# A reordered set of seams in a two-block transformer kernel on one Trainium2 core

## What was changed

Nine entries, each at one seam. (1) The turn of the last q block is behind the first k block, on TensorE and ScalarE. (2) In the differential attention VectorE does the low parts of the step before between the output and the scores of the present step, and no longer at the end of the step. (3) The turns of the rotated ckv columns lag by two blocks. (4) In the second half of the output projection a block plans at most 2 new units at its last token block and not 4, and VectorE's last split there is behind the last addition. (5) The loads up to the first two steps of the dilated attention are asked for ahead of a wait for the k projection. (6) The four squared tiles of the dilated output are added up by VectorE in three additions, and TensorE sums over rows with 8 matmuls instead of 32. (7) The first block of v rows is loaded earlier, into another place (`T3`). (8) In the mixer's second output half no units are planned at the last token block, and the loads up to its second token block (before: up to the end of the first half) are asked for ahead of a wait for low parts. (9) In the first `up` ScalarE and VectorE run both their `mix_line` steps behind the first half (before: one behind each of two), and TensorE has its second one in the middle of the second half's matmuls.

```diff
...
-def pe_tokens(pe, key, n, t, us, waits, last, emptied, later=()):
+def pe_tokens(pe, key, n, t, us, waits, last, emptied, later=(), units=4):
     for _ in pe_tokens_steps(pe, key, n, t, us, waits, last, emptied, later):
         pass
-    W.pump(key, times=4 if last else 1)
-
-def pe_half(pe, key, unit, m, s_, last, waits=()):
+    W.pump(key, times=units if last else 1)
+
+def pe_half(pe, key, unit, m, s_, last, waits=(), amid=None):
...
         i = pe.mm(Bk[b][0:m, :], lo, AH[:, k, tok], False, k == 7)
+        if amid and k == 3:
+            amid()
     i.then_inc(*mm_done(*key))
...
             output(q, *unit(name, q), Bk[at(name, "o", q)], stat((name, "r", q), 2))
+        if name == "diff" and s:
+            W.lo(dve, (name, s - 1))
         if s < n:
...
             output(q, *unit(name, q), Bk[at(name, "o", q)], stat((name, "r", q), 2))
-        if s < n + 3:
+        if name != "diff":
             W.lo(dve, (name, s))
...
 GW, GB = MASK[:, 0:512], MASK[:, 512:1024]
-VT = AF[:, 4096:8192].rearrange("p (t d) -> p t d", t=8)
+VT8 = AF[:, 4096:8192].rearrange("p (t d) -> p t d", t=8)
+
+def VT(t):
+
+    return VT8[:, t, :] if t else T3[:, 512:1024]
+
 half = [AF[:, 512 * k:512 * k + 512] for k in (*range(8), *range(16, 32))]
...
             turn_rope(("q", t - 1), rot_qk[0], t - 1)
-    turn_rope(("q", 7), rot_qk[0], 7)
     allb.ids, allb.i = list(range(8)), -1
...
         pe_tokens(pe, ("k", t), 512, t, us, [], t == 7, rot_sin["k", t])
-        if t:
-            turn_rope(("k", t - 1), rot_qk[0], t - 1)
+        turn_rope(*((("k", t - 1), rot_qk[0], t - 1) if t else (("q", 7), rot_qk[0], 7)))
     us = W.take4(pe, "v")
...
         pe_tokens(pe, ("ckv", t), 320, t, us, [], t == 7, rot_sin["kr", t])
-        if t:
-            turn_kr(t - 1)
+        if t > 1:
+            turn_kr(t - 2)
...
             pe_tokens(pe, key, 512, t, us, [], t == 7, out_act[key])
-            if kind == 0 and t == 0:
-                turn_kr(7)
+            if kind == 0 and t < 2:
+                turn_kr(6 + t)
             elif 3 <= t < 7:
...
         for t in range(8):
-            pe_tokens(pe, ("out", c, t), 512, t, us, [], t == 7, out_dve["out", c, t])
+            pe_tokens(pe, ("out", c, t), 512, t, us, [], t == 7, out_dve["out", c, t], units=2 if c else 4)
             if c == 1:
...
     for t in range(8):
-        pe_tokens(pe, ("mixout", 1, t), 512, t, us, [], t == 7, out_act["mixout", 1, t])
+        pe_tokens(pe, ("mixout", 1, t), 512, t, us, [], t == 7, out_act["mixout", 1, t], units=0)
         mix_line()
...
             for j in range(2):
-                free[pe_half(pe, ("up", g, j, s_), ws[j], 128, s_, s_ == 1)] = [relu_out[g, j, s_]]
-                if g == 0 and s_ == 0:
+                amid = mix_line if g == s_ == 0 and j == 1 else None
+                free[pe_half(pe, ("up", g, j, s_), ws[j], 128, s_, s_ == 1, amid=amid)] = [relu_out[g, j, s_]]
+                if g == s_ == j == 0:
                     mix_line()
...
         b = bank["mix", "ss"] = allb.next()
-        wait_all(pe, free[b] + [ms_sum["mixa", p] for p in range(4)] + [load["hsel"]])
+        wait_all(pe, free[b] + [ms_mean["mixa", "squares"], load["hsel"]])
         for t in range(8):
-            for p in range(4):
-                m = pe.mm(Bk[b][:, 2 * t:2 * t + 2], mix_sq[p][:, 128 * t:128 * t + 128], hsel, p == 0, p == 3)
+            m = pe.mm(Bk[b][:, 2 * t:2 * t + 2], mix_sq[0][:, 128 * t:128 * t + 128], hsel, True, True)
         m.then_inc(*mm_done("mix", "ss"))
...
         yield
-        wait_pair(b, [load["vt", t // 2]])
-        straight(b, lambda c, q, j: (Xb[z][lo(c), lo(4 * q + j)], VT[lo(c), t, lo(2 * j + q)])).then_inc(*pr_pe("xv", t))
+        wait_pair(b, [load["vt", t // 2 if t else "first"]])
+        straight(b, lambda c, q, j: (Xb[z][lo(c), lo(4 * q + j)], VT(t)[lo(c), lo(2 * j + q)])).then_inc(*pr_pe("xv", t))
         emptied(b, pr_act["xv", t])
...
                 for q in range(2):
-                    m = pe.mm(Bk[4][lo(q), lo(4 + j)], KH[z][lo(c), lo(2 * j + q)], VT[lo(c), t, lo(2 * j + q)], False, True)
+                    m = pe.mm(Bk[4][lo(q), lo(4 + j)], KH[z][lo(c), lo(2 * j + q)], VT(t)[lo(c), lo(2 * j + q)], False, True)
             m.then_inc(*ch_pe("D", n))
...
                     q = c ^ k
-                    pe.mm(Bk[6][lo(c), lo(4 * q + j)], AK[z][lo(c), lo(4 * q + j)], VT[lo(c), t, lo(2 * j + q)], True, False)
+                    pe.mm(Bk[6][lo(c), lo(4 * q + j)], AK[z][lo(c), lo(4 * q + j)], VT(t)[lo(c), lo(2 * j + q)], True, False)
                 for c in range(2):
...
             turn_out(("q", t - 1), qT3, t - 1, [scaled["h", 3]], -0.125)
-    turn_out(("q", 7), qT3, 7, scale=-0.125)
     act.wait_ge(*lam_dve["prod"])
...
             turn_out(("k", t - 1), kT3, t - 1)
+        else:
+            turn_out(("q", 7), qT3, 7, scale=-0.125)
     W.hi(act, "v")
...
         act.act(jsq[:, 0:256], Bk[at("ckv", t)][:, 0:256], ACT.Square, acc=stat("ssk", 8)[:, t:t + 1]).then_inc(*out_act("ckv", t))
-        if t:
-            turn_kr(act, t - 1)
+        if t > 1:
+            turn_kr(act, t - 2)
     W.hi(act, ("g", 1, 0))
...
             spill(("g", 1, kind, t), ACT.Copy)
-            if kind == 0 and t == 0:
-                turn_kr(act, 7)
+            if kind == 0 and t < 2:
+                turn_kr(act, 6 + t)
     for h in range(4):
...
                 W.hi(act, key)
-                if g == 0 and s_ == 0:
+                if g == s_ == j == 0:
+                    mix_line()
                     mix_line()
...
         for t in range(8):
-            W.lo(dve, ("out", c, t))
+            if (c, t) != (1, 7):
+                W.lo(dve, ("out", c, t))
             dst = X1[:, t, 512 * c:512 * c + 512]
...
             dve.tt(dst, Bk[at("out", c, t)], dst, ALU.add).then_inc(*out_dve("out", c, t))
+            if (c, t) == (1, 7):
+                W.lo(dve, ("out", c, t))
             if c == 1:
...
                 W.lo(dve, key)
-                if g == 0 and s_ == 0:
+                if g == s_ == j == 0:
+                    mix_line()
                     mix_line()
...
     dve.wait_ge(*zero_dve["less"])
+
+    for p in (0, 2):
+        wait_all(dve, [ms_sum["mixa", p], ms_sum["mixa", p + 1]])
+        dve.tt(mix_sq[p], mix_sq[p], mix_sq[p + 1], ALU.add).then_inc(*ms_mean("mixa", "pair", p))
+    wait_all(dve, [ms_mean["mixa", "pair", 2]])
+    dve.tt(mix_sq[0], mix_sq[0], mix_sq[2], ALU.add).then_inc(*ms_mean("mixa", "squares"))
     count = [0]
...
     def bonus(t):
-        dve.wait_ge(*load["vt", t // 2])
-        dve.tt((QS[0] if t == 7 else Y2).rearrange("p (h d) -> p h d", h=8), VT[:, t, :].rearrange("p (h d) -> p h d", h=8),
+        dve.wait_ge(*load["vt", t // 2 if t else "first"])
+        dve.tt((QS[0] if t == 7 else Y2).rearrange("p (h d) -> p h d", h=8), VT(t).rearrange("p (h d) -> p h d", h=8),
                bc(bon[:, 8 * t:8 * t + 8], 64), ALU.mult).then_inc(*gn_dve("bonus", t))
...
     get("dil", MASK[:, 576:1024], a["c_dil"])
-    W.load_until(sp, ("k2", 3, 1))
+    W.load_until(sp, ("dil", 1))
     wait_all(sp, [mm_done["k2", 3, 1]] + [store["v2", t] for t in range(6)])
...
     get("gn_b", GB, row("gn_b_2"))
-    wait_all(sp, [store["v", c, h] for c in range(4) for h in range(2)])
+    wait_all(sp, [store["v", c, 0] for c in range(4)] + [el_dve["b1", 3]])
+    get(("vt", "first"), VT(0), vd3[:, 0, :])
+    wait_all(sp, [store["v", c, 1] for c in range(4)])
     get("gate_up", UPS[0:96, :], a["gate_up_2"][0])
...
     for j in range(4):
-        get(("vt", j), VT[:, 2 * j:2 * j + 2, :], vd3[:, 2 * j:2 * j + 2, :])
+        get(("vt", j), VT8[:, max(2 * j, 1):2 * j + 2, :], vd3[:, max(2 * j, 1):2 * j + 2, :])
     W.load_until(sp, ("mixw", 1))
...
     get("norm_mix_post", MASK, row("norm_mix_post_2"))
-    W.load_until(sp, ("mixout", 0, 7))
+    W.load_until(sp, ("mixout", 1, 1))
     wait_all(sp, [m_lo[t, 0] for t in range(8)] + [store["x1", t] for t in range(8)])
...
         if t == 4:
```

## What the kernel has to compute

```python
def first_block(x, ...):
    h = rms_norm(x, norm_in)
    dq, dk, dv, dgate, cq, ckv, kr, mgate, g_diff, g_mla = split(h @ w_in)
    o_diff = causal_multimap_attention(rope(dq), rope(dk), dv, [1, -lam])   # 4 heads, 2 maps
    o_diff = rms_norm(o_diff, diff_subln) * (1 - lambda_init) * silu(dgate)
    q, kv = rms_norm(cq) @ w_uq, rms_norm(ckv) @ w_ukv
    o_mla = causal_attention([q_nope, rope(q_rope)], [k_nope, rope(kr)], mv) * silu(mgate)
    merged = sigmoid(g_diff) * (o_diff @ w_proj_diff) + sigmoid(g_mla) * (o_mla @ w_proj_mla)
    return rms_norm(x + merged @ w_out, norm_final)

def second_block(x, ...):
    z = rms_norm(x, norm_mix_pre) @ w_in_first
    attn = rms_norm(dilated_attention(z.q, z.k, z.v), attn_out_gain)
    rw = rwkv7(token_shift(z.rest), ...)
    x = x + rms_norm(concat(attn, rw) @ w_out_2, norm_mix_post)
    f = square(relu(rms_norm(x, norm_ffn_pre) @ w_ffn_up)) @ w_ffn_down
    return x + rms_norm(f, norm_ffn_post)
```

## Where the time went without the edit

| | |
|---|---|
| time, median of 3 | 2557.53 us (2553.08 to 2558.63) |
| the profiled execution's own time | 2557.01 us |
| its span in the trace | 2555.2 us |
| mean granted clock of TensorE | 0.969 of full speed |
| TensorE busy | 2416.4 us (95%) |
| weight loads busy (beside the matmuls) | 1908.4 us (75%) |
| VectorE busy | 1009.2 us (39%) |
| ScalarE busy | 784.9 us (31%) |
| GpSimd busy | 286.3 us (11%) |
| chain that ended last: TensorE's share | 86% |

### Its profile

How to read it: one execution, slowest core, us unless ns; L and a number is a source line. 1 busy time by engine, 2 the same in 40 slices (tenths; PEclk the granted TensorE clock), 3 DMA queues, 4 the chain that set the end, 5 groups by cost and what they waited for, 6 DMA issues and landing times.

```text
span 2555.2 us, 41682 instructions
## 1 busy us (share of the span) xinstructions
PE 2416.4 (95%) x18116; PEld 1908.4 (75%) x18116; DVE 1009.2 (39%) x1798; ACT 784.9 (31%) x1471; POOL 286.3 (11%) x313
## 2 busy tenths in 40 slices
PE   7899989999999999898999989989799999999998
PEld 6777668988466458785787878877678888888886
DVE  6224542121143234312524535663833434343444
ACT  4123442221233223313524524432522121212212
POOL 1200002120101020000000011220311010000003
PEclk9999999999999999998989989999899999999999
DMA  4110112122101432311011130003311111111103
GB/s 152 33 50 30 50 54 67 39 82 86 57 1 54 136 123 76 89 37 34 3 61 50 40 103 17 17 20 132 124 33 51 49 50 50 50 50 50 50 25 132
DMA packets 113529, 153.53 MB, mean 60 GB/s; under 512 B 13922, under 2 KB 74594, under 8 KB 113027
## 3 DMA queue, kind: packets, MB, share of 16 engines
q1 hardware_dynamic: 105570, 122.55, 15.2%
q0 software_dynamic: 7776, 28.32, 2.9%
HBM read 122.01 MB, written 28.84 MB: 59 GB/s over the span
## 4 chain that ended last, share of the span: by engine, by line
PE 86%; DVE 5%; ACT 3%; issue 3%; DMA 3%; POOL 1%; SPq 0%; DVEq 0%; ACTq 0%; POOLq 0%
PE PS L101 81%; PE PS L104 5%; DVE R L71 1%; DVE Wr L63 1%; ACT Wr L97 1%; DMA RAWS<-w_in 1%; DVE Ar L63 1%; DMA R<-x 1%; DVE W L63 1%; DMA RAWS<-w_in_first 1%; ACT C L97 0%; ACT PS L98 0%; DVE R L63 0%; POOL R L63 0%; ACT A L97 0%
## 5 line engine op out<-in xcount | busy, mean ns | idle before, releaser
L101 PE MATMUL PS<-Wr,Ar 128*128 128x512 f32 (+2 forms) x2976 | 701.8, 393 | 4.1 <-ACT C L97 2.1
L101 PEld LDWEIGHTS PS<-Wr,Ar 128*128 128x128 f32 x2976 | 553.7, 193 | 120.9 <-ACT C L97 9.5
L101 PE MATMUL PS<-Ar,Wr 128*128 128x512 f32 (+1 forms) x2592 | 611.3, 397 | 3.6 <-DVE Ar L63 3.6
L101 PEld LDWEIGHTS PS<-Ar,Wr 128*128 128x128 f32 (+1 forms) x2592 | 494.8, 192 | 110.5 <-DVE Ar L63 4.0
L101 PE MATMUL PS<-Wr,Rr 128*128 128x512 f32 x1536 | 350.6, 389 | 0.0
L63 DVE TENSOR_TENSOR Wr<-RAWS,Wr 128x1024 fp32r<-128x1024 f32 (+2 forms) x147 | 175.7, 1203 | 411.9 <-ACT Wr L97 410.7
L101 PEld LDWEIGHTS PS<-Wr,Rr 128*128 128x128 f32 x1536 | 288.4, 188 | 59.8
L97 ACT ACTIVATE Wr<-RAWS 128x1024 fp32r<-128x1024 f32 (+2 forms) x147 | 151.1, 1038 | 418.2 <-PE PS L101 348.9
L63 DVE TENSOR_TENSOR R<-PS,R 128x512 f32<-128x512 f32 x240 | 160.9, 688 | 136.0 <-PE PS L101 136.0
L97 ACT ACTIVATE R<-PS 128x512 f32<-128x512 f32 (+3 forms) x128 | 70.0, 556 | 401.7 <-PE PS L101 228.7
L101 PE MATMUL PS<-R 64*64 64x64 f32 (+12 forms) x2276 | 156.4, 334 | 21.4 <-DVE C L76 10.3
(11 more groups left out here) (137 smaller groups left out, 1988.0 us busy)
## 6 DMA issues: line engine op xcount, KB each, us to landing
RAWS<-w_in SPq DMA_DIRECT2D x35, 512.0 KB, 4.4
RAWS<-w_ffn_up SPq DMA_DIRECT2D x32, 512.0 KB, 4.0
RAWS<-w_ffn_down SPq DMA_DIRECT2D x32, 512.0 KB, 3.5
RAWS<-w_in_first SPq DMA_DIRECT2D x25, 512.0 KB, 4.1
weights_kept<-C POOLq DMA_DIRECT2D x32, 256.0 KB, 2.3
RAWS<-w_out SPq DMA_DIRECT2D x16, 512.0 KB, 5.1
C<-weights_kept SPq DMA_DIRECT2D x32, 256.0 KB, 2.6
x_kept<-R POOLq DMA_DIRECT2D x16, 512.0 KB, 2.9
```

The lines of the kernel that those rows point to most:

```text
L101: return self.e.matmul(out, l, r, start=start, stop=stop) if self.e else self.none
```

## A guess before measuring

TensorE was taken to bound the kernel, 2416 us of a 2555 us span, with only its idle stretches winnable. The terms' middle figures summed to 30 us, less 4, giving 2531 us, range 2514 to 2549.

## Timing with the edit

Faster: a run takes 3.2% less time than it did.

The changed kernel takes 2472.61 us (median, 2470.95 to 2474.39) against 2556.04 us (2553.08 to 2558.63) for the kernel before, measured beside it: a ratio of 0.9675, 95% interval 0.9661 to 0.9689, or 83 us less. The profiled spans are 2469.9 and 2555.2 us, 85.3 us apart.

What follows compares the result with a forecast made beforehand.

Steps and rivals of the forecast that it cites:

- 4 taken off again at the end: Deduction from the 30 us sum of middle figures, because a removed wait is often followed by the next close behind.
- in the output projection: First turn of the scaled rows waits 8.2 us behind splits; about 3 won, since their scaling is itself a chain.
- beside the differential attention: TensorE waits 12.3 us for VectorE, mostly behind weight splits; moving the split wins about 4 us.
- at the mixer's end: TensorE waits 13.4 us for scaled rows; fewer splits and an earlier scaling step win about 5 us.
- The ckv turns: Two turns of ckv columns wait 5.6 us in all for GpSimd's copy; a lag of two blocks wins about 4.
- the start of the dilated attention: 8.2 of 10.3 us of waits goes to VectorE behind a late weight load; loading it earlier wins about 6.
- the last q turn: Start of the k projection: 6.6 us wait for GpSimd's rotated q rows; moving the turn behind one k block wins about 5.
- the v rows: TensorE's wait for the v rows costs 4.3 us; about 3 won.
- The four squared tiles: Row sums of the dilated output: 24 small matmuls taken out, three VectorE additions put in; 0 to 1 us won.
- the chain stays: Mixer's end: the chain of sums, roots and scalings remains, so only about 5 of the 13.4 us wait is won.
- The feared cost: Differential attention: the split, moved to the middle of the next step, may delay the score reduction instead; about 4 us won.
- The way to the other side: Waits shift, splits slow all 32 differential attention steps by 0.4 us each, output-seam weights arrive late: 2566 us; slower at 0.05.

## Afterwards

### Why the prediction was wrong

The forecast was 2531 us with a range of 2514 to 2549, a gain of 26 us; the gain was 83 (2556.04 to 2472.61 us). The direction and every place were right, the size was a third of the truth. The main cause of the gain: in the kernel before, TensorE was made to wait, or to do narrow work, at about nine places, and at most of them it then also ran a stretch at half clock. Between the two traces 50.6 us of idle time went away and 34.7 us of busy time, with the work of TensorE the same but for 24 narrow matmuls. The forecast had 26 us of idle time and nothing of busy time but the 0 to 1 us of those matmuls. So of the 59 us by which the forecast falls short of the 85.3 between the spans, about 25 are waits that it took to stay, and about 34 are the price of the clock and of narrow matmuls, which it put at next to nothing.

1. The rule for every term was the wait of TensorE in the list of waits, cut by about half, because a removed wait is often followed by the next. The waits counted came to 58.6 us (6.6, 12.3, 5.6, 8.2, 4.3, 8.2 and 13.4) and 30 were taken, with 4 taken off again at the end. TensorE's idle time in fact fell by 50.6 us. The discount, a habit and not read from rows, failed in three terms above all: in the output projection 3 us were taken of 8.2, and 6.9 of idle time went; beside the differential attention 4 of 12.3, and 10.4 went; at the mixer's end 5 of 13.4, and 14.5 went. The ckv turns (4 taken of 5.6) gave all 5.6, and the start of the dilated attention 6.3 where 6 were taken. At two places the reason given for the discount was true: behind the last q turn the wait of 6.6 us gave way to one of 3.1 for ScalarE, whose chain goes back to a weight load, and at the v rows the wait of 4.3 to one of 3.3 for VectorE, so that 4.2 and 1.0 us of idle time went, with 5 and 3 forecast.

2. The price of the clock was left out. In the kernel before, a 1.91 us wait is followed by 24 matmuls that take 5.31 us where they take 3.76 after, and a 5.2 us wait by a block of 7.8 where it takes 5.7. With the ckv turns and the output seam changed alone, two stretches with 13.8 us of waits became 18.7 us shorter. In the kernel before the granted clock is 0.50 and then 0.75 in the two stretches from 518 to 522 us, and 0.56 from 1800 to 1805, where these two blocks run. Not every wait has this price: at the start of the dilated attention a wait of 8.2 us shrank to 1.9, and the stretch's busy time stayed (142.4 and 142.7 us). The trace of before had shown the price: a mean granted clock of 0.969, and equal blocks of 24 matmuls that took 5.7 us in most places and 7.8 or 8.3 in some.

3. The four squared tiles added up by VectorE were put at 0 to 1 us, as 24 small matmuls for three additions. Alone they brought 10.2 us (ratio 0.9960, 0.9944 to 0.9975), and in the trace 11.8 in that place: 32 two-column matmuls in one go took 10.98 us, 8 take 1.70, and the wide block behind them 5.75 us instead of 8.28. The term counted neither the price of a two-column matmul (about 0.2 us at full clock) nor the fall of the clock while they ran; the timeline of the kernel before shows both. With 24 such matmuls put back on the changed kernel the place took 10.2 us more in one go, and 5.5 in groups of 8 between wide ones.

4. The end of the mixer was put at 5 us and gave 20.6 (14.5 idle and 6.1 busy), the largest piece. The prediction took the wait for scaled rows, 13.4 us, as a chain of sums, roots and scalings that stays. Most of it was not that chain: ScalarE, in order, stood 11.74 us in front of a copy for the next stage's weights, whose load SyncE had issued behind 4 MB of kept rows, and the sums of squares stood behind that copy. With the two loads issued ahead and nothing else changed, ScalarE stood 0.45 us, the stretch was 8.9 us shorter and the kernel 7.2 (ratio 0.9972, 0.9951 to 0.9994). With all of the mixer's entries it was 19.4 us faster (0.9924, 0.9899 to 0.9948). The step that failed is "the chain stays": it was read from the engine named in the wait, and not from what that engine had itself waited for.

5. Differential attention, put at 4 us, gave 14.3 in its two stretches (10.4 idle, 3.9 busy). The feared cost, a split that delays the score reduction, came small: in the stretch with all the reductions TensorE's waits for them rose from 0.3 to 1.3 us, and the stretch is 5.8 us shorter. This entry was not run alone, so its share is only read from the two traces. The same holds for the turn of the last q block (5 forecast, 4.1 found), the loads of the dilated attention (6 and 6.0) and the v rows (3 and 1.9), whose sizes came out near the forecast. For the last q turn and the v rows that is so only because another wait came in.

6. The way to the other side (2566 us, splits slowing all steps and weights late at the output seams) did not happen. Three disjoint parts of the change, each alone on the kernel before, gained 10.2 us (the squared tiles), 19.4 (the mixer's end) and 17.9 (the ckv turns and the output projection), 47.5 together. The stretches of the four entries that were not run alone (the last q turn, the differential attention, the dilated loads, the v rows) are 26.3 us shorter between the two traces. The 9 us that are then left of 83 are within the intervals of the three runs, which are 4 to 6 us to either side for each; no stretch became longer by more than 0.15 us.

### What to carry to other kernels

Where TensorE bounds a kernel, price a wait at its length and at what the same matmuls take behind it against elsewhere; equal blocks of different length on the timeline are the sign, even where the engine is busy throughout. Follow a wait back one engine further than the list names: an in-order engine that stands in front of work for the next stage holds up the work of this one, and the remedy can be one load issued earlier. Many two-column matmuls in a row are dear; add the tiles up on an idle engine first, or put the matmuls between wide ones.

### What the runs showed of the hardware

The granted clock falls to 0.50 while TensorE is 100% busy, if what it does is two-column matmuls in one go (1314 to 1320 us of before, within 64 records, two for each of 32 matmuls); 16 of these records between wide blocks leave it at 1.00. The Trainium skill, "TensorE: Matmul & The Clock Gate", section "HAM oscillation — how this bites in real kernels", ties the fall to waits in TensorE's work; in this place there was none.

Where exactly the clock falls in such a place is not the same in every kernel (one trace of each): over the same 213 records of the row sums the kernel before took 38.57 us at a mean clock of 0.82, and with the ckv turns and the output projection changed alone, which leaves them as they are, 35.33 us at 0.90. So a part's gain by its stretch can be off by 3 us when other parts move, the 11.8 us of the squared tiles too.

A two-column f32 matmul, with 128 x 128 weights of its own, took 0.21 us at full clock (8 in 1.70 us), and one of the 512-column matmuls of the split products 0.23 us (24 in 5.58). 256 times fewer columns saved almost nothing here, but the two differ in more than width: the wide ones read operands written as fp32r and leave one record each, the narrow ones read f32 and leave two. No run has the same type at both widths.
